# Second input projection and query projection: two products a group instead of three

## The diff under test

`stationary` is gone. Both stages call `wide`. Each tile is now in two halves of its bank and is taken out in two steps: ACT copies the upper half (`in_q_part`), DVE adds the lower one a step later (`inev`, `qT`). For the gu tiles the Gelu follows in place two steps behind the copy, with a count of its own (`gug`), for which POOL now waits. The semaphores of two earlier stages with the same pattern are merged into one (`qk_up_part`).

```diff
--- before.py
+++ after.py
@@ -298,18 +298,6 @@
             wh, wl = hi[:, j * 128:(j + 1) * 128], lo[:, j * 128:(j + 1) * 128]
             e.matmul(both, wh, X.hl[:, :, k, 0:nt], start=(k == 0), stop=False, skip_group_check=True)
             m = e.matmul(dst[:, 0:nt], wl, X.h[:, k, 0:nt], start=False, stop=(k == KC - 1), skip_group_check=True)
-        m.then_inc(S("piece"), 1)
-
-    def stationary(e, g, q, X, dst):
-
-        wait_piece(e, g)
-        hi, lo = hiR[:, g % NQ, :], loR[:, g % NQ, :]
-        for j in range(4):
-            k = 4 * q + j
-            wh, wl = hi[:, j * 128:(j + 1) * 128], lo[:, j * 128:(j + 1) * 128]
-            e.matmul(dst, wh, X.h[:, k, :], start=(k == 0), stop=False)
-            e.matmul(dst, wh, X.l[:, k, :], start=False, stop=False)
-            m = e.matmul(dst, wl, X.h[:, k, :], start=False, stop=(k == KC - 1))
         m.then_inc(S("piece"), 1)
 
     def moving(e, g, xh, xl, dsts, first, last):
@@ -616,7 +604,7 @@
                     e.wait_ge(S("dl_u1"), 2 * (h - 1))
                 else:
                     e.wait_ge(S("sb_z"), h - 1)
-            e.copy(QK[:, (2 * h + kind) % 4, a, :], bank[j % 2][:, T:2 * T]).then_inc(S("qk_part"), 1)
+            e.copy(QK[:, (2 * h + kind) % 4, a, :], bank[j % 2][:, T:2 * T]).then_inc(S("qk_up_part"), 1)
         for h in range(8):
             d = s - (16 * h + 8)
             seg = (slice(0, 128), slice(128, 384))
@@ -681,7 +669,7 @@
         j, left = divmod(s - 5 if s != 128 else 124, 4)
         if left == 0 and 0 <= j < 32 and s != 129:
             to = QK[:, (2 * (j // 4) + 1 - j // 2 % 2) % 4, j % 2, :]
-            e.wait_ge(S("qk_part"), j + 1)
+            e.wait_ge(S("qk_up_part"), j + 1)
             e.tensor_tensor(to, to, bank[j % 2][:, 0:T], ALU.add).then_inc(S("qk"), 1)
         for h in range(8):
             d = s - (16 * h + 8)
@@ -779,10 +767,10 @@
         e.wait_ge(S("piece"), P_UP + (4 * t + 4 if t >= UPQ else 13 + t))
         if t >= 3:
             e.wait_ge(S("conv"), 2 * (t - 2))
-        e.copy(up[t % 3][:, :], bank[t % 8][:, T:2 * T]).then_inc(S("up_part"), 1)
+        e.copy(up[t % 3][:, :], bank[t % 8][:, T:2 * T]).then_inc(S("qk_up_part"), 1)
 
     def dve_up_sum(e, t):
-        e.wait_ge(S("up_part"), t + 1)
+        e.wait_ge(S("qk_up_part"), 32 + t + 1)
         e.tensor_tensor(up[t % 3][:, :], up[t % 3][:, :], bank[t % 8][:, 0:T], ALU.add).then_inc(S("up_sum"), 1)
 
     def act_tap(e, t, ch, dst):
@@ -879,19 +867,24 @@
                              stop=True)
             m.then_inc(S("gm_mix"), 1)
 
+    def in_tile(j):
+
+        p, v = divmod(j, 6)
+        if v >= 4:
+            return guT[:, 2 * p + v - 4, :]
+        return grT[:, 2 * p + v // 2, :] if v % 2 else xp[2 * p + v // 2][:, 2:258]
+
     def act_mixer(e, s):
         j, d = divmod(s - 4, 4)
         if d == 0 and 0 <= j < 24:
-            p, v = divmod(j, 6)
             e.wait_ge(S("piece"), P_IN + 4 * j + 4)
-            if v >= 4:
-                e.activation(guT[:, 2 * p + v - 4, :], bank[j % 3][:, 0:T], ACT.Gelu_apprx_tanh).then_inc(S("inev"), 1)
-            elif v % 2:
-                e.copy(grT[:, 2 * p + v // 2, :], bank[j % 3][:, 0:T]).then_inc(S("inev"), 1)
-            else:
-                if j == 0:
-                    e.wait_ge(S("xpz"), 16)
-                e.copy(xp[2 * p + v // 2][:, 2:258], bank[j % 3][:, 0:T]).then_inc(S("inev"), 1)
+            if j == 0:
+                e.wait_ge(S("xpz"), 16)
+            e.copy(in_tile(j), bank[j % 3][:, T:2 * T]).then_inc(S("in_q_part"), 1)
+        j, d = divmod(s - 6, 4)
+        if d == 0 and 0 <= j < 24 and j % 6 >= 4:
+            e.wait_ge(S("inev"), j + 1)
+            e.activation(in_tile(j), in_tile(j), ACT.Gelu_apprx_tanh).then_inc(S("gug"), 1)
         p, d = divmod(s - 16, 24)
         if d == 0 and 0 <= p < 4:
             for i in range(2):
@@ -952,6 +945,10 @@
             e.copy(XA.h[:, 8 + c, :], gm[c % 2][:, :]).then_inc(S("gm_hi"), 1)
 
     def dve_mixer(e, s):
+        j, d = divmod(s - 5, 4)
+        if d == 0 and 0 <= j < 24:
+            e.wait_ge(S("in_q_part"), j + 1)
+            e.tensor_tensor(in_tile(j), in_tile(j), bank[j % 3][:, 0:T], ALU.add).then_inc(S("inev"), 1)
         for p in range(4):
             d = s - 24 * p
             if d in (17, 18, 19):
@@ -1017,7 +1014,7 @@
         if d in (0, 4) and 0 <= p < 4:
             c = 2 * p + d // 4
             e.wait_ge(S("gm_add"), c + 1)
-            e.wait_ge(S("inev"), 6 * p + 5 + d // 4)
+            e.wait_ge(S("gug"), c + 1)
             e.tensor_tensor(gm[c % 2][:, :], gm[c % 2][:, :], guT[:, c, :], ALU.mult).then_inc(S("gm_mul"), 1)
         p, d = divmod(s - 25, 24)
         if d in (0, 4) and 0 <= p < 4:
@@ -1115,7 +1112,7 @@
             c, d = 0, 7 - s
         if d == 0 and 0 <= c < 16:
             e.wait_ge(S("piece"), P_Q + (4 * c + 4 if c else 7))
-            e.copy(qT[c][:, :], bank[c % 4][:, 0:T]).then_inc(S("qT"), 1)
+            e.copy(qT[c][:, :], bank[c % 4][:, T:2 * T]).then_inc(S("in_q_part"), 1)
         h, d = divmod(s - TK0, TKP)
         if d == 1 and 0 <= h < 8:
             for tb in range(2):
@@ -1135,6 +1132,12 @@
                 e.mul(selb[:, 2, half(tb)], bank[4][:, 256:384], 4096.0).then_inc(S("sel_g"), 1)
 
     def dve_choice(e, s):
+        c, d = divmod(s - 5, 4)
+        if s in (5, 8):
+            c, d = 0, 8 - s
+        if d == 0 and 0 <= c < 16:
+            e.wait_ge(S("in_q_part"), 24 + c + 1)
+            e.tensor_tensor(qT[c][:, :], qT[c][:, :], bank[c % 4][:, 0:T], ALU.add).then_inc(S("qT"), 1)
         lo8, hi8 = slice(0, 8), slice(8, 16)
         chains = [(0, 0), (0, 1), (1, 0), (1, 1)]
         for h in range(8):
@@ -1665,7 +1668,7 @@
             else:
                 e.wait_ge(S("inev"), j - 2)
             for q in range(4):
-                stationary(e, P_IN + 4 * j + q, q, XB, bank[j % 3][:, 0:T])
+                wide(e, P_IN + 4 * j + q, q, XB, bank[j % 3], T)
                 pe_mixer(e, 4 * j + q)
         for n, (fb, k) in enumerate(WO2_ORDER):
             pair = (2 * (fb % 2), 2 * (fb % 2) + 1)
@@ -1685,7 +1688,7 @@
             pe_norm_next(e, 3, n)
             if c == 0:
                 e.wait_ge(S("nlo"), 24 + 2 * q + 2)
-            stationary(e, P_Q + n, q, XA, bank[c][:, 0:T])
+            wide(e, P_Q + n, q, XA, bank[c], T)
             pe_choice(e, n)
         for c in range(QQ, 16):
             if c == 2:
@@ -1693,7 +1696,7 @@
             elif c >= 4:
                 e.wait_ge(S("qT"), c - 3)
             for q in range(4):
-                stationary(e, P_Q + 4 * c + q, q, XA, bank[c % 4][:, 0:T])
+                wide(e, P_Q + 4 * c + q, q, XA, bank[c % 4], T)
                 pe_choice(e, 4 * c + q)
         for r, (i0, i1) in enumerate(RANGES):
             n = i1 - i0
```

## What the kernel has to compute

```python
n = rms_norm(h, mix_norm_g[l])
z = n @ w_in[l]                       # 2048 -> 4096, second input projection
xr, gr, gu, gv = ...                  # four parts of 1024 columns
a_out = recurrent_group(xr, gr, ...)  # conv over xr, gates from it, scans; gelu(gr) * h
b_out = spatial_gating_group(gu, gv, ...)   # gelu(gu) * mixed(layer_norm(gelu(gv)))
h = h + concatenate([a_out, b_out]) @ w_out[l]
# peer:
q = (x @ w_q)                         # 2048 -> 2048, query projection
s = q . sub_keys                      # 8 heads x 2 halves x 128 keys, then top-k, softmax
                                      # chosen experts: gelu(x . u) * g, times v
```

## Baseline

| | |
|---|---|
| median of 3 runs | 2924.33 us (2921.91 to 2925.18) |
| span of the profiled execution | 2929.1 us; no other time of it is given |
| PE busy | 2879.7 us (98%), 18454 matmuls |
| PEld busy | 2632.2 us (90%) |
| DVE busy | 2173.2 us (74%), 3394 instructions |
| ACT busy | 1563.7 us (53%), 2400 instructions |
| POOL busy | 520.2 us (18%) |
| chain that ended last | PE 83%, DVE 9%, ACT 3%, DMA 3%, issue 2% |
| granted clock of TensorE, mean | 0.997 |

### Its profile

The page is one execution under the profiler, slowest core; times in us unless marked ns, Lnnn a source line. Parts: engine busy times, 40 slices in busy tenths (PEclk is TensorE's granted clock), DMA queues, the critical chain, the costliest instruction groups (busy, mean ns, idle before and its releaser), DMA issues.

```text
span 2929.1 us, 45746 instructions
## 1 busy us (share of the span) xinstructions
PE 2879.7 (98%) x18454; PEld 2632.2 (90%) x18454; DVE 2173.2 (74%) x3394; ACT 1563.7 (53%) x2400; POOL 520.2 (18%) x348
## 2 busy tenths in 40 slices
PE   9999999999999999999999999999999999999998
PEld 8888888888888888899898899999999999999897
DVE  5566566666666445666689888888999988998886
ACT  4467755555555444577444556444556444556444
POOL 0011101111111000033120000443111342112631
PEclk9999999999999999999999999999999999999999
DMA  7544455555556554644564556898767898677894
GB/s 260 176 157 144 149 182 189 186 186 187 187 187 215 197 191 158 219 170 174 218 202 161 211 188 205 325 355 330 240 227 243 323 349 312 232 244 259 315 337 153
DMA packets 105661, 654.64 MB, mean 223 GB/s; under 512 B 12398, under 2 KB 13806, under 8 KB 37870
## 3 DMA queue, kind: packets, MB, share of 16 engines
q1 hardware_dynamic: 80684, 561.54, 54.5%
q0 software_dynamic: 24768, 90.19, 8.4%
HBM read 646.39 MB, written 4.19 MB: 222 GB/s over the span
## 4 chain that ended last, share of the span: by engine, by line
PE 83%; DVE 9%; ACT 3%; DMA 3%; issue 2%; SPq 0%; ACTq 0%; DVEq 0%
PE ps L299 26%; PE ps L300 13%; PE ps L1415 10%; PE ps L321 6%; PE ps L323 6%; PE ps L322 6%; PE ps L1417 5%; DVE loR L281 3%; PE ps L311 3%; PE ps L310 3%; PE ps L312 3%; DMA ring<-in_u_rows_dram,idx 2%; PE ps L1319 1%; ACT hiR L273 1%; DVE ring L1476 1%
## 5 line engine op out<-in xcount | busy, mean ns | idle before, releaser
L281 DVE TENSOR_TENSOR loR<-raw,hiR 128x1024 fp32r<-128x1024 f32 x1017 | 1257.0, 1241 | 627.2 <-ACT hiR L273 622.0
L273 ACT CAST hiR<-raw 128x1024 fp32r<-128x1024 f32 x1026 | 1070.7, 1049 | 761.3 <-PE ps L1417 233.7
L299 PE MATMUL ps<-XA,hiR 128*128 128x428 f32 (+1 forms) x3936 | 1326.5, 388 | 11.8 <-DVE loR L281 10.9
L300 PE MATMUL ps<-XA,loR 128*128 128x214 f32 (+1 forms) x3936 | 1067.1, 271 | 0.0
L299 PEld LDWEIGHTS ps<-XA,hiR 128*128 128x128 f32 x3936 | 740.1, 188 | 112.7 <-DVE loR L281 7.4
L300 PEld LDWEIGHTS ps<-XA,loR 128*128 128x128 f32 x3936 | 748.2, 190 | 0.6
L1415 PE MATMUL ps<-hl,hiR 128*128 128x428 f32 x2048 | 637.1, 373 | 13.6 <-DVE loR L281 13.5
L1417 PE MATMUL ps<-hl,loR 128*128 128x214 f32 x2048 | 536.5, 262 | 0.0
L1415 PEld LDWEIGHTS ps<-hl,hiR 128*128 128x128 f32 x2048 | 386.9, 189 | 35.2 <-issue 16.2
L1417 PEld LDWEIGHTS ps<-hl,loR 128*128 128x128 f32 x2048 | 392.5, 192 | 0.2 <-issue 0.2
L1455 POOL DMA_INDIRECT ring<-in_u_rows_dram,idx x86 | 137.3, 1597 | 628.7 <-DVE ring L1476 552.4
(11 more groups left out here) (310 smaller groups left out, 3536.0 us busy)
## 6 DMA issues: line engine op xcount, KB each, us to landing
raw<-in_u_dram SPq DMA_DIRECT2D x128, 1024.0 KB, 4.9
raw<-in_v_dram SPq DMA_DIRECT2D x128, 1024.0 KB, 6.9
raw<-in_w_up_dram SPq DMA_DIRECT2D x86, 1024.0 KB, 4.8
raw<-in_w_down_dram SPq DMA_DIRECT2D x43, 1024.0 KB, 4.9
raw<-in_w_in_qk_dram SPq DMA_DIRECT2D x32, 1024.0 KB, 4.9
raw<-in_w_out_dram SPq DMA_DIRECT2D x32, 1024.0 KB, 4.9
...
```

The costliest lines, as they stand in the source:

```text
L273: e.copy(hiR[:, r:r + 2, :], raw[n % NR][:, q:q + 2, :]).then_inc(S("hi"), 1)
L281: e.tensor_tensor(loR[:, r:r + 2, :], raw[n % NR][:, q:q + 2, :], hiR[:, r:r + 2, :].bitcast(F32), ALU.subtract).then_inc(S("lo_pool" if p ...
L299: e.matmul(both, wh, X.hl[:, :, k, 0:nt], start=(k == 0), stop=False, skip_group_check=True)
L300: m = e.matmul(dst[:, 0:nt], wl, X.h[:, k, 0:nt], start=False, stop=(k == KC - 1), skip_group_check=True)
```

## Forecast, written ahead of the run

PE, ACT and DVE were taken to form one loop with almost no slack, 0.09 us at each burst's end. 0.3 + 10.7 + 2.7 + 4.9 = +18.6 us on 2924.3 gave 2942.9 us, range 2931 to 2950.

## Timing with the edit

Run time went up by 0.58%.

| | before | after |
|---|---|---|
| median of 4 runs each, same chip | 2923.12 us (2921.62 to 2925.18) | 2941.47 us (2939.68 to 2941.52) |
| ratio | | 1.0058 [1.0046, 1.0070] |
| span of the profiled execution | 2929.1 us | 2940.0 us |

The change costs 18.35 us. The two profiled spans differ by 10.9 us only, because the profiled execution of before holds the stop of 4.39 us at 2747.29 and the low clock behind it, which that of after does not: the last stage takes 237.1 us there and 230.6 in after. Everything ahead of that point is compared stage by stage. A stage starts where PE's first matmul of it starts in the trace; the last stage of the experts starts 1479.29 us behind the second input projection before and 1496.56 us behind it after, 17.27 us more. Where the other 1.1 us of the medians arises, one trace of each does not tell.

The account below looks back on a forecast made before the run.

Parts of the forecast that it names:

- (a): First input projection burst: two sums ahead of a loR make PE wait 0.4 us, 0.1 regained; +0.3 us.
- (b): Three full input projection bursts: ACT's 2.99 plus DVE's 0.68 for two sums, less 0.09 slack; 3 x 3.58 = +10.7 us.
- (c): Fourth burst, in the second output projection: only ACT's added 2.99 us, less 0.32; +2.7 us.
- (d): Query projection into the expert stage: PE's start hangs on DVE's last sum; +2.4 us, PE standing still some 4.5 us.
- (e): Granted clock at the experts' start: falls to 1.2 GHz for 6.8 us after PE's stop; +2.5 us lost.
- PE's saving: Both projections: 640 groups at 0.353 instead of 0.360 us, 4.5 us if PE alone decides; swallowed inside the bursts.
- R1: Rival, faster: PE alone decides, as in the up-projection; 2919.8 us, chance 0.05.
- R2: Rival, about the same: bursts eat unseen slack, only the entry to the experts costs; 2927.7 us, chance 0.06.
- R3: Rival, slower: DVE's sums take 0.96 us each since POOL works too, 11.2 us more; 2954.1 us, chance 0.04.
- R4: Rival: the short product gains no pace, groups stay at 0.360 us; 2944 us, chance 0.08.
- R5: Rival: the forecast without the fall of the clock; 2940.4 us, chance 0.24.
- R6: Rival: ACT runs empty before a table switch, each as long as two loads, 10.3 us more; 2953.2 us, chance 0.03.

Follow-up runs that it names:

- experiment 6: Kernel before, three equal products and no added sums, but gate tiles copied out first and their Gelu run two steps later; 2936.85 us, ratio 1.0031.
- 5: Changed kernel with gate Gelus ahead of the first Sigmoids and the query projection in three equal products as before; 2930.11 us, ratio 1.0012.
- 10: Kernel before, but query projection in new form (ACT copies both halves, POOL sums) and 8 of 24 input tiles in new form; 2924.89 us, ratio 1.0013.
- 3: Changed kernel with the input projection put back as before, only the query projection in the new form; 2929.22 us, ratio 1.0019.
- 1: Changed kernel with each gate tile's Gelu one step earlier on ACT, ahead of the first Sigmoids, without the eight added table loads; 2934.6 us, ratio 1.0038.
- experiment 12: Kernel before, but query projection in new form, ACT copying both halves, DVE summing from SBUF, and the x store sent in two later halves; 2930.09 us, ratio 1.0012.
- experiment 8: Changed kernel with input projection as before and the odd query tiles' sums, from the third on, one step earlier on DVE; 2935.8 us, ratio 1.0029.
- experiment 7: Changed kernel with the odd query tiles' sums, from the third on, one step earlier on DVE, ahead of the index search; 2944.8 us, ratio 1.0060.
- experiment 4: Changed kernel with three products of 256 columns, all its copies, sums, table loads and waits kept; values come out wrong; 2942.6 us, ratio 1.0067.

## Afterwards

### Why the prediction was right, and where not

The median forecast was 2942.9 us and the runs gave 2941.47; the difference 18.6 against 18.35. In the traces the steps below come to 17.3 us, so a part of the closeness is luck. By its own steps:

**(a) First burst, +0.3.** From the start of the stage to the first gate product it is 33.52 us (1246.34 - 1212.82), before 33.56 (1246.29 - 1212.73). PE does wait 0.31 us for a loR at 1233.06, but has it back by then. The step gives 0, not 0.3.

**(b) Three bursts, 3 x 3.58 = 10.7.** The three distances between the four gate products grow by 3.24, 3.30 and 3.26 us, together 9.8. The mechanism is as forecast: PE's stops are on loR and each below 1 us, behind ACT's gapless stretch. ACT's share is exact (2.99, experiment 6). The term that was too large is DVE's 0.68 for two sums: DVE's gapless stretch up to the taps' end went from 15.88 us (1269.20 to 1285.08) to 16.19 (1314.47 to 1330.66), 0.31 more. The two sums are there, but the pair of taps behind them now takes 1.50 us instead of 1.84 and gives half back. The same 0.3 us came out in experiments 5 and 10; why the pair is shorter was not looked into. In the changed kernel, DVE in order of time:

```profile
1314.47 1.23 DVE L281 TENSOR_TENSOR loR<-raw,hiR 128x1024 fp32r<-128x1024 f32 x1 [2.12 <-ACT hiR L273]
...
1325.09 0.41 DVE L951 TENSOR_TENSOR grT<-grT,ps 128x256 f32<-128x256 f32 x1
1325.42 1.50 DVE L962 SCALAR_TENSOR_TENSOR lX<-xp,lv,lX 128x256 f32<-128x256 f32 x2
...
1328.52 2.14 DVE L962 SCALAR_TENSOR_TENSOR lX<-xp,lv,lX 128x256 f32<-128x256 f32 x4
```

**(c) Fourth burst, +2.7.** Measured 2.16 in the output projection and 0.45 more wait at its first product (0.92 against 0.47), which the table counts in the input projection: 2.6. Experiment 6 gives 2.64 with the loads alone.

**(d) Entry into the experts, +2.4, and (e) the clock, +2.5.** Together 4.9, measured 3.27 + 1.60 = 4.87. The sum agrees by luck, the parts don't, and one cause was missed. In the query projection I let DVE's idle time take the sums for nothing. The changed kernel in order of time, ACT, DVE and PE:

```profile
1504.76 1.05 ACT L273 CAST hiR<-raw 128x1024 fp32r<-128x1024 f32 x1 [7.47 <-DMA raw<-in_w_q_dram]
1505.71 0.37 ACT L1115 COPY qT<-ps 128x256 f32<-128x256 f32 x1
...
1506.11 0.42 DVE L1140 TENSOR_TENSOR qT<-qT,ps 128x256 f32<-128x256 f32 x1 [2.81 <-ACT qT L1115]
...
1506.59 1.16 PE L1095 MATMUL ps<-skT,qT 128*128 128x128 f32 x8 [0.95 <-DVE qT L1140]
...
1520.15 0.40 DVE L1140 TENSOR_TENSOR qT<-qT,ps 128x256 f32<-128x256 f32 x1
...
1520.60 1.16 PE L1095 MATMUL ps<-skT,qT 128*128 128x128 f32 x8 [1.56 <-DVE qT L1140]
```

A cast waits for its load, the copy stands behind the cast, the sum waits for the copy, and with it DVE's candidate block; PE's scores wait 0.95 us for the sum and, once DVE has fallen behind, 1.56 us at the next head. Before, ACT waited for the same load, but the scores hung on the copy alone and came after it:

```profile
1491.30 1.05 ACT L273 CAST hiR<-raw 128x1024 fp32r<-128x1024 f32 x1 [5.92 <-DMA raw<-in_w_q_dram]
```

PE has no stop in the whole stage there, up to the 0.46 us at its end. These 2.5 us are the step that failed: I took the sums in the query projection as covered by DVE's 4.8 us of idle time, and the added wait makes PE feel a late load that the old order absorbed. The first of the two stops follows the load: the cast starts 28.36, 28.31 and 27.92 us behind the stage's first product in after, 3 and 1, and the stop is 0.95, 0.90 and 0.46 us. Moving the store was tried only with the sums taken from SBUF (experiment 12), not in the changed kernel itself. Against the stops stand PE's saving, 2.12 us in this stage (100.29 to 98.17 us of work) where 1.8 was forecast, and an entry stop that is shorter than forecast. 2.51 + (3.34 - 0.46) - 2.12 is the measured 3.27. The entry:

```profile
1577.11 0.37 ACT L1115 COPY qT<-ps 128x256 f32<-128x256 f32 x1 [1.66 <-PE ps L300]
...
1579.95 0.40 DVE L1140 TENSOR_TENSOR qT<-qT,ps 128x256 f32<-128x256 f32 x1
...
1580.41 0.72 PE L299 MATMUL ps<-XA,hiR 128*128 128x428 f32 x1 [3.34 <-DVE qT L1140]
```

3.34 us instead of 4.5. The place is as forecast: ACT had copied by 1577.48, and the sum came 2.5 us later, between the search and the candidate block.

The clock fell, but for less. It was at 0.5, the level of 1.2 GHz, for 3.41 us from 1580.36 and for 3.41 us from 1607.67, not 6.8 in one piece. The experiments price it: the experts' first stage takes 245.39 to 245.47 us in the ten traces without a fall at its entry, 247.00 and 247.04 where it fell for 3.41 us (after, experiment 8), 248.23 and 248.18 where it fell for 6.83 us (experiments 1 and 3). The fall at 1607.67 costs nothing: experiment 7 has one at 1607.86 and takes 245.42 us; PE waits for DVE there anyway. That is 1.6 and 2.8 us, near the 2.5 of the forecast for the longer fall. The stages behind don't settle whether all of it arrives at the end.

**PE's saving, 4.5 us, swallowed in the input projection.** Right there (experiment 4: 0.26 us). In the query projection it was 0.0083 us a group and not 0.007.

**The rivals.** R1 and R2 are out by the result. R3, sums of 0.96 us: all 24 sums of the input projection took 0.395 to 0.422 us and the 16 of the query projection 0.391 to 0.422. R4, no gain of pace: out. R5, no fall: the clock fell, yet for so little that its 2940.4 is as near as the forecast. R6, a switch at twice the price: out by experiment 6, where two loads and a pass cost 2.99 us. The Trainium skill, "ScalarE: Activation LUTs", section What ACT_TABLE_LOAD costs, would have the drain on top of each 1283 ns; the rows show the load at 1294.02, 0.39 us behind the copy's start at 1293.63, and no drain. With it the distance of experiment 6 would have been about 44.7 us, an estimate from the page; it is 41.94.
